# A two-layer hybrid decoder trunk on one core: where the second layer's memory keys, values and attention are made, and which engine makes some low parts

### Which function is being tuned?

```python
def memory_attention(q_mem, mem_k, mem_v):
    qh = q_mem.reshape(B, S, MEM_HEADS, MEM_HEAD_DIM)
    s = jnp.einsum('bshd,bmhd->bhsm', qh, mem_k).astype(jnp.float32) * (MEM_HEAD_DIM ** -0.5)
    p = jax.nn.softmax(s, axis=-1)
    return jnp.einsum('bhsm,bmhd->bshd', p, mem_v).reshape(B, S, MEM_WIDTH)

# inside diff_attention, for each block of 128 queries: n = 0, 1 are its two score maps
    s = jnp.einsum('nbhqd,nbhkd->nbhqk', qb, kb) * scale
    s = jnp.where(k_pos[None, :] <= q_pos[:, None], s + bias, -jnp.inf)
    p = jax.nn.softmax(s, axis=-1)
    o = jnp.einsum('bhqk,bhkd->bhqd', p[0] - lam * p[1], vh[:, :, :end])

mem_n = rmsnorm(mem, mem_norm_g)
for i in range(2):
    hn = rmsnorm(h, norm_mix_g[i])
    kv = (mem_n @ w_mem_kv[i]).reshape(B, MEM_LEN, 2, MEM_HEADS, MEM_HEAD_DIM)
    proj = hn @ (w_in_a if i == 0 else w_in_b)     # ends in q_mem
    tok = rglru_mixer(...) if i == 0 else diff_attention(...)
    mo = memory_attention(q_mem, kv[:, :, 0], kv[:, :, 1])
    h = h + jnp.concatenate([tok, mo], axis=-1) @ w_out[i]
    h = h + hier_moe(rmsnorm(h, norm_ffn_g[i]), ...)   # 16 experts, 2 for each token
return rmsnorm(h, final_norm_g)
```

### What does the change do?

It does five things.

1. `second_kv` and the ScalarE copies that belong to it leave the routing of layer 0. They now stand behind the last expert of layer 0, and the experts' small tiles move from `memT` to a part of `hnT`, so that `memT` lives through the experts. The bias rows, which lay there, keep two buffers in place of six.
2. The two units for `second_kv` are loaded behind the expert weights, with only the first unit of the next projection beside them; the second and third follow once the memory's units are used.
3. The eight memory steps of layer 1 become steps 24 to 31 of the pipeline of differential attention. Their weights are scaled by GpSimd (before: VectorE), and the turned weights and results use its one bank each (before: two).
4. The low parts of units `QMA`, `OUTA` and the first three of layer 1's projection are made by VectorE and no longer by GpSimd; VectorE's low parts in the recurrence come one chunk later.
5. The high part of unit `OUTA + 2` is made behind the first memory attention, no longer inside it.

```diff
-    return INA + RING <= n < QMA
+    return INA + RING <= n <= OUTA or INB <= n < INB + RING
+def dve_lows(n):
+    return sum(low_by_dve(k) for k in range(INA, n + 1))
...
-        mflat = memT[:, :, :].rearrange("p k m -> p (k m)")
+        mflat = hflat[:, 2304:3840]
...
-        relrows = hflat[:, 1536:1536 + HEADS * REVLEN].rearrange("p (h m) -> p h m", h=HEADS)
+        relrows = hflat[:, 1536:1536 + 2 * REVLEN].rearrange("p (h m) -> p h m", h=2)
...
         MS = len(MSTEPS)
+        ND = len(STEPS)
+        N = ND + MS
         CAT_PAIRS = (HEADS + 2) // 2
...
             load_gain(0)
-            for n in range(OUTA + 3, INB):
-                load_unit(n)
+            load_unit(OUTA + 3)
...
                     sp.dma_start(xs_d[t * P:(t + 1) * P, :], xr[:, t, :]).then_inc(xs_out, 16)
-                sp.wait_ge(unit_used, (INB, UNITS)[L])
+                sp.wait_ge(unit_used, (KV1, UNITS)[L])
                 load_up(L, 2)
...
                     sp.wait_ge(e_up, NE - 1)
-                    for n in range(INB, INB + RING):
+                    for n in range(KV1, KV1 + RING):
                         load_unit(n)
...
                 if L == 0:
-                    for n in range(INB + RING, INB + 6):
+                    for n in range(KV1 + RING, INB + 6):
                         load_unit(n)
...
             for c in range(RB):
-                if c == RB - 3:
-                    low(QMA)
-                if c == RB - 2:
-                    low(OUTA)
                 put_chunk(c)
...
             expert_rows(0)
-            for n in range(INB, INB + RING):
-                low(n)
             overflow_rows(0)
...
             def weights(i):
-                b, hd = STEPS[i]
-                nk, e = (b + 1) * P, E[i % 4]
+                e = E[i % 4]
                 pool.wait_ge(d_rec, i + 1)
+                if i >= ND:
+                    e = e[:, :, 0:MEM]
+                    pool.tensor_tensor(e, e, rec[:, i % 4, :].unsqueeze(2).to_broadcast([P, 2, MEM]), ALU.mult).then_inc(d_p, 1)
+                    return
+                nk = (STEPS[i][0] + 1) * P
                 pool.tensor_tensor(ratio[:, 0:1], rec[:, i % 4, 1:2], rsum[:, i % 4, 0:1], ALU.mult).then_inc(d_ratio, 1)
...
-            for i in range(len(STEPS)):
+            for i in range(N):
                 weights(i)
...
                     low(OUTB + 1)
-            subnorm(NT - 1)
             low_cat(1)
-            pool.wait_ge(m_oev, 2 * MS)
+            pool.wait_ge(d_oev, N)
             low(OUTB + 2)
...
-                    if i == 2 and L == 1:
-                        block_out(NT - 1)
-                        act.wait_ge(d_otev, 2 * NT)
...
-                    if i == 2 + done and L == 0:
-                        high(OUTA + 2)
...
                 def softmax(i):
-                    b, hd = STEPS[i]
-                    s, nk = i % 2, (b + 1) * P
+                    s = i % 2
                     act.wait_ge(d_nmx, i + 1)
+                    if i >= ND:
+                        act.wait_ge(d_pt, i - 3)
+                        for n in range(2):
+                            last = act.activation(E[i % 4][:, n, 0:MEM], bank(2 * s + n)[:, 0:MEM], ACT.Exp,
+                                                  bias=nmx[:, s, n:n + 1], accum_out=rsum[:, i % 4, n:n + 1])
+                        last.then_inc(d_exp, 1)
+                        return
+                    nk = (STEPS[i][0] + 1) * P
                     for n in range(2):
...
                 def turned(i):
-                    b, hd = STEPS[i]
+                    tiles = STEPS[i][0] + 1 if i < ND else 2 * MT
                     s = i % 2
...
                         act.wait_ge(d_o, i - 1)
-                    act.activation(PTs[s][:, 0:b + 1, :], bank(4).rearrange("p (c q) -> p c q", c=4)[:, 0:b + 1, :],
+                    act.activation(PTs[s][:, 0:tiles, :], bank(4).rearrange("p (c q) -> p c q", c=4)[:, 0:tiles, :],
                                    ACT.Copy).then_inc(d_ptev, 1)
                 def result(i):
+                    act.wait_ge(d_o, i + 1)
+                    if i >= ND:
+                        t, hp = MSTEPS[i - ND]
+                        act.activation(cat[:, HEADS + hp, t * P:(t + 1) * P], bank(5)[:, 0:P], ACT.Copy).then_inc(d_oev, 1)
+                        return
                     hd = STEPS[i][1]
-                    act.wait_ge(d_o, i + 1)
                     if hd == 0 and i // HEADS >= 2:
...
-                n = len(STEPS)
+                n = N
                 act.wait_ge(small_in, 32)
...
                 for i in range(n + 3):
-                    if i + 1 < n and i != 1:
+                    if i + 1 < ND and i != 1:
                         far_scores(i + 1)
...
                             block_out((i - 3) // HEADS - 1)
+                    if i >= n:
+                        if i == n:
+                            act.wait_ge(d_otev, 2 * NT)
+                        high_cat(1, i - n)
+                act.wait_ge(d_oev, N)
+                high_cat(1, CAT_PAIRS - 1)
...
                 act.activation(rg_e, rg_e, ACT.Exp).then_inc(r_pexp, 1)
-                if L == 0:
-                    second_kv_job(0)
                 act.wait_ge(r_exp, 2 + 2 * L)
                 act.activation(rdiff, rdiff, ACT.Exp).then_inc(r_pexp, 1)
-                if L == 0:
-                    for j in range(1, 4):
-                        second_kv_job(j)
...
                         relative_bias(e - BIAS_STEP)
+                result(NE - 1)
                 if L == 0:
                     high(INB)
-                result(NE - 1)
+                    for j in range(4):
+                        second_kv_job(j)
...
             memory_attention(0)
+            high(OUTA + 2)
             high(OUTA + 3)
...
             experts_act(0)
+            overflow(0)
+            norm(3, lambda t: act.wait_ge(c_done, t + 1), lambda t: xs[:, t, :])
             for n in range(1, RING):
                 high(INB + n)
-            overflow(0)
-            norm(3, lambda t: act.wait_ge(c_done, t + 1), lambda t: xs[:, t, :])
             skewed_bias()
...
             diff_attention(lambda: store_unit(QMB - INB))
-            memory_attention(1)
             high(OUTB + 3)
...
                                   ALU.subtract).then_inc(up_low[0], 1)
+            def low(n):
+                dve.wait_ge(unit_hi, split_before(n) + 1)
+                dve.tensor_tensor(part(ring_lo, n), part(ring, n), part(ring_hi, n).bitcast(F32), ALU.subtract
+                                  ).then_inc(unit_lo_dve, 1)
...
                         decay(c - 1)
-                    if INA + RING + c < QMA:
-                        n = INA + RING + c
-                        dve.wait_ge(unit_hi, split_before(n) + 1)
-                        dve.tensor_tensor(part(ring_lo, n), part(ring, n), part(ring_hi, n).bitcast(F32), ALU.subtract
-                                          ).then_inc(unit_lo_dve, 1)
+                    if 1 <= c and INA + RING + c - 1 <= OUTA:
+                        low(INA + RING + c - 1)
...
-                        if i == 1 and L == 1:
-                            dve.wait_ge(d_oev, len(STEPS))
...
-                    if i == 1 and L == 1:
-                        squares_of(NT - 1)
...
                 def scores(i):
+                    s = i % 2
+                    S = ps[:, 2 * s:2 * s + 2, :]
+                    dve.wait_ge(d_s, i + 1)
+                    if i >= ND:
+                        dve.wait_ge(d_exp, i - 1)
+                        dve.tensor_reduce(nmx[:, s, :], S[:, :, 0:MEM], AXX, ALU.max, negate=True).then_inc(d_nmx, 1)
+                        return
                     b, hd = STEPS[i]
-                    s, nk = i % 2, (b + 1) * P
+                    nk = (b + 1) * P
                     near = min(nk, NEAR)
                     far = nk - near
-                    S = ps[:, 2 * s:2 * s + 2, :]
-                    dve.wait_ge(d_s, i + 1)
                     if i >= 4:
...
                 def weights(i):
-                    b, hd = STEPS[i]
                     dve.wait_ge(d_exp, i + 1)
...
-                n = len(STEPS)
+                n = N
                 dve.wait_ge(b_mask, 1)
...
             experts_dve(0)
+            low(INB)
             overflow(0)
             norm(3, hnT, "mix1", lambda t: combine(0, t))
+            for n in range(INB + 1, INB + RING):
+                low(n)
             diff_attention()
-            memory_attention(1)
             low_cats(1)
...
-                if L == 0:
-                    pe.wait_ge(a_cat, RB)
-                else:
-                    pe.wait_ge(d_nmx, len(STEPS))
+                pe.wait_ge(a_cat, RB)
...
-                    if i == 1 and L == 1:
-                        pe.wait_ge(d_ptev, len(STEPS))
-                        pe.wait_ge(d_oev, len(STEPS))
...
-                    if i == 2 and L == 1:
-                        turn_out(NT - 1)
```

(73 more changed lines are left out.)

### Where does the old version spend its time?

One profiled execution on the slowest core, in us unless ns is written; L12 is line 12 of the kernel. 1 busy time (PEld: TensorE's weight loads), 2 busy tenths in 40 slices (PEclk: granted clock), 3 DMA queues, 4 the chain that ended last, 5 costly groups with the idle time before them and its releaser, 6 DMA issues.

```text
span 999.9 us, 10377 instructions
## 1 busy us (share of the span) xinstructions
PE 833.0 (83%) x3928; PEld 605.3 (61%) x3928; DVE 452.6 (45%) x651; ACT 471.7 (47%) x694; POOL 417.9 (42%) x257
## 2 busy tenths in 40 slices
PE   4899996699779999994399999875899389999970
PEld 3666654478567667662277897553578267676740
DVE  1657788634525545331700002755624545554416
ACT  4436656732135666553412224875623146565621
POOL 2510022233035766655414332785341146767531
PEclk8999997799989999997599999976899689999995
DMA  7222225112548999957125322000011759999826
GB/s 284 85 85 91 76 84 186 49 64 85 211 157 301 340 373 356 362 204 301 57 74 213 109 100 77 9 1 1 22 43 56 267 194 341 354 371 361 312 89 241
DMA packets 35667, 174.58 MB, mean 175 GB/s; under 512 B 8320, under 2 KB 10016, under 8 KB 19360
## 3 DMA queue, kind: packets, MB, share of 16 engines
q1 hardware_dynamic: 23600, 152.10, 41.2%
q0 software_dynamic: 9984, 19.13, 5.4%
q10 hardware_dynamic: 2032, 2.67, 0.8%
HBM read 164.82 MB, written 24.25 MB: 189 GB/s over the span
## 4 chain that ended last, share of the span: by engine, by line
PE 61%; DVE 13%; ACT 9%; DMA 6%; POOL 5%; issue 5%; SPq 1%; DVEq 0%; POOLq 0%; ACTq 0%; PEldq 0%
PE ps L1512 28%; PE ps L1806 18%; PE ps L1707 7%; DMA ring<-in_units 4%; PE ps L1768 3%; POOL ring_low L493 2%; ACT ring_high L721 2%; DVE arena L1139 2%; DMA arena<-expert_rows 1%; DVE h L1390 1%; PE ps L1525 1%; ACT L797 1%; DVE arena L1166 1%; PE ps L1662 1%; POOL hnT_low L505 1%
## 5 line engine op out<-in xcount | busy, mean ns | idle before, releaser
L493 POOL TENSOR_TENSOR ring_low<-ring,ring_high 128x2048 fp32r<-128x2048 f32 (+1 forms) x22 | 97.3, 4428 | 120.9 <-ACT ring_high L721 96.5
L1512 PE MATMUL ps<-expw,memT 128*128 128x512 f32 x256 | 115.3, 593 | 0.6 <-ACT memT L947 0.6
L1512 PE MATMUL ps<-expw_low,ring_high 128*96 128x512 f32 (+1 forms) x256 | 105.6, 412 | 7.7 <-issue 3.7
L1512 PE MATMUL ps<-hnT_low,ring_high 128*96 128x512 f32 (+1 forms) x256 | 100.7, 393 | 0.0
L1512 PE MATMUL ps<-expw_low,ring_low 128*96 128x512 f32 (+1 forms) x256 | 100.7, 393 | 0.0
L721 ACT ACTIVATE ring_high<-ring 128x2048 fp32r<-128x2048 f32 (+1 forms) x27 | 48.1, 1785 | 80.7 <-DMA ring<-in_units 80.3
L1806 PE MATMUL ps<-ring_high,arena_low 128*128 128x512 f32 x240 | 81.9, 410 | 2.9 <-DVE arena_low L1316 2.9
L537 POOL TENSOR_TENSOR expw_low<-expw,arena_low 128x2048 fp32r<-128x2048 f32 x12 | 61.8, 5153 | 38.8 <-ACT arena_low L701 38.8
L1512 PEld LDWEIGHTS ps<-expw,memT 128*128 128x128 f32 x256 | 46.3, 190 | 47.4 <-issue 47.2
L1806 PE MATMUL ps<-expw_low,arena_low 128*128 128x512 f32 x176 | 71.4, 406 | 0.0
L1806 PE MATMUL ps<-arena_low 128*128 128x512 f32 x192 | 65.2, 412 | 4.7 <-DVE arena_low L1316 4.7
(11 more groups left out here) (258 smaller groups left out, 1899.4 us busy)
## 6 DMA issues: line engine op xcount, KB each, us to landing
expw<-in_experts SPq DMA_DIRECT2D x76, 1024.0 KB, 9.9
ring<-in_units SPq DMA_DIRECT2D x31, 1024.0 KB, 5.0
ring<-in_experts SPq DMA_DIRECT2D x20, 1024.0 KB, 8.0
arena<-expert_rows SPq DMA_DIRECT2D x16, 512.0 KB, 7.0
xs_rows<-arena SPq DMA_DIRECT2D x8, 512.0 KB, 11.9
h<-in_x SPq DMA_DIRECT2D x4, 512.0 KB, 10.2
out<-xs_all SPq DMA_DIRECT2D x4, 512.0 KB, 2.6
bias_rows<-hnT ACTq DMA_DIRECT2D x6, 192.0 KB, 6.1
```

Of the source, the lines that this page charges most:

```text
L493: pool.tensor_tensor(part(ring_lo, n), part(ring, n), part(ring_hi, n).bitcast(F32), ALU.subtract).then_inc(unit_lo, 1)
L1512: ins = mm(dst, lhsT, rhs, start=(k == 0), stop=(k == len(pairs) - 1))
```

### What were the times without the change?

| what | value |
|---|---|
| median of three runs | 1000.45 us (997.8 to 1001.48) |
| time of the profiled execution | 1001.62 us |
| span of the profiled execution | 999.9 us |
| busy: TensorE (PE), VectorE (DVE), ScalarE (ACT), GpSimd (POOL) | 833.0, 452.6, 471.7, 417.9 us |
| share of TensorE in the chain that ended last | 61% |
| granted TensorE clock, 460 to 486 us | 0.57 of full |
| last product of layer 0's experts ends / first transpose of the next norm begins | 461.6 / 485.6 us |
| a `combine` operation (DVE h L1390) on the second tile | 1.29 us |
| first operation of `conv` (DVE arena L1139) at 136.78 and 152.83 us in the chain | 5.32 and 4.91 us |
| POOL subtracting one whole unit (L493) | 4428 ns |
| DVE subtracting one half of an expert's weights, of a unit's size (L1096) | 2745 ns |

### What happened to the run time?

The kernel now needs 2.8% less time.

| what | before | after |
|---|---|---|
| median of the runs | 1000.97 us (4 runs) | 972.6 us (4 runs, 971.43 to 973.97) |
| ratio | | 0.9723, 95% interval 0.9697 to 0.9749 |
| time / span of the profiled execution | 1001.62 / 999.9 us | 971.43 / 969.7 us |
| busy: PE, DVE, ACT, POOL | 833.0, 452.6, 471.7, 417.9 us | 828.7, 440.8, 471.4, 405.8 us |
| share of TensorE in the chain that ended last | 61% | 71% |

The kernel got 28 us faster; 981 us was forecast, with 974 to 990 as the range. No engine lost much work: TensorE is busy 4.3 us less and the span is 30.2 us shorter, so waits went. Cut at the same events of both chains, the two spans compare as follows.

A forecast was written before the change was run, and what follows sets the result against it. TensorE was taken to set the pace where it has products, the change acting in the gaps between them. Gains of 6.3 + 6 + 1 + 4 + 1 + 1.5 = 19.8 us gave 981 us, range 974 to 990.

The forecast's parts named there:

- the term for the recurrence: Recurrence: two VectorE stalls of about 5 us go, two subtractions of 2.7 us come; 1 us gained.
- the term behind the experts: TensorE's idle stretch behind layer 0's experts: three low parts leave GpSimd, freeing VectorE's first addition; about 6 us gained.
- The stalls in the recurrence: Recurrence: two VectorE stalls of about 5 us, which the period hardly showed, so their removal counted little.
- Routing of layer 0: Last logits to first expert product: without four memory products 7.0 us less, minus about 0.7 for colder TensorE; 6.3 us.
- the memory products just fit: Behind the experts: products and copies need about 17 us, ending near 478, before transposes start near 479.6.
- The extra microsecond that a warmer TensorE was to give: Behind layer 0's experts: a warmer TensorE may give 1 us more.
- Memory steps of layer 1: First memory scores to output projection, 27.1 us: in the pipeline the steps start without the drain; 4 us gained.
- The high part taken out of the first memory attention: First memory attention: taking the high part out of it gives 1.5 us.
- The strongest way to a slower kernel: Half-clock memory products delay the norm by 12, recurrence stretches 5, merged pipeline 8 slower: 1006 us; chance of slower 0.02.

### Why the prediction fell short

The change made the kernel 28 us faster, 1000.97 to 972.6 us (ratio 0.9723, interval 0.9697 to 0.9749); 981 us had been forecast, with a range of 974 to 990. The direction was right, and the gains lay in the five places that the forecast named. Their sizes did not all hold. What failed is the term for the recurrence, which was put at 1 us and gave 11.4 of the 30.2 us between the two profiled executions; the term behind the experts was more than twice too large.

**The recurrence, forecast 1 us, measured 11.4: the main cause.** The forecast priced only that GpSimd's two whole-unit subtractions would stop holding VectorE off. It gave no price to the other half of the same edit, that VectorE makes the low part of a weight unit one chunk later. That half was the larger. VectorE sat idle 21.9 us ahead of five low parts until ScalarE's high part was there; ScalarE made it behind a tanh that waited for VectorE; and the scan stood behind the low part. The two engines took turns around a unit that TensorE needed only in a later chunk. With the later place alone, put into the kernel before, the kernel took 993.3 us (ratio 0.9940) and the recurrence 101.9 us in place of 109.2. With the old place put back into the kernel after, it took 985.8 us in place of 972.6 and the recurrence 109.7 in place of 97.8. Of the gain, up to 1.6 us can be the difference of one load: two traces with the same recurrence program differ by that much (109.2 and 107.6 us).

**The stalls in the recurrence: a misreading.** The forecast knew two stalled convolutions, of 5.32 and 4.91 us, and priced them low because the period of a chunk hardly showed them. The period was the same for another reason. In the kernel before, the chunks with a low part on VectorE took 14.4 us, because of the loop between the two engines. The two chunks with a stall had no such low part and took 15.3 and 14.9 us. The one chunk with neither took 10.7 us. So the stalls were not hidden; two different delays were about equally long. This is also why the two parts of the edit are not a sum. Moved to VectorE at the old place, the two low parts gave nothing (109.7 us), as the loop then came into their two chunks, which took 15.4 us each. With the later place they gave 4.1 us (101.9 to 97.8). Put back on GpSimd they made the median of the kernel after 3 us longer, 975.6 us, and the recurrence 101.9 us again.

The Trainium skill, page "SBUF — State Buffer", section "Who interferes with whom", says that a VectorE instruction with two SBUF inputs, or in a two-port mode, and a GpSimd instruction that reads SBUF exclude each other, and that the later one waits. By that rule the trace agrees: with GpSimd subtracting a unit from 128.42 us on, the convolution's first operation, begun at 128.84, took 4.45 us against 0.55 without.

**Routing of layer 0, forecast 6.3 us, measured 6.0.** The four memory products held up the first expert, and layer 1's routing, which has none, was the right measure: the stretch fell from 29.96 to 22.69 us. The first two experts then took 1.3 us more, where 0.7 had been set for a TensorE at a lower clock. The granted clock was 0.77 in place of 0.82 in the two experts, and 0.68 in place of 0.90 from the last logits to the third expert. This term was not tested by a run of its own.

**Behind the experts, forecast 6 + 1 us, measured 2.9.** The forecast said that the long first addition (7.25 us against 1.29) was VectorE held off by GpSimd's three subtractions. That was right: with these three on VectorE in the kernel before it took 1.28 us and the stretch was 5.5 us shorter, the kernel 995.6 us (ratio 0.9959). The step that failed is "the memory products just fit". It compared the end of the copies with the first transposes. ScalarE copies each product out, and its next work in program order is the norm's squares, which began 4.2 us ahead of the transposes; the last copy came at 457.87 us and the first tile was ready at 454.5, so the norm began 4.5 us late. Without the memory products (the second layer then uses the first's keys and values) the squares began at 454.35, but the projection only 2.3 us earlier in its stretch, as the second tile's rows landed at 454.75 and stand ahead of the first tile's mean square. About 1 us of that was paid back: the first unit took 13.63 us at a granted clock of 0.81, against 12.61 at 0.88 with the memory products. The extra microsecond that a warmer TensorE was to give against the kernel before did not show: that unit took 12.54 us there, also at 0.88.

**Memory steps of layer 1, forecast 4 us, measured 6.3.** The mechanism was right and the size too small. The forecast counted from the first memory scores to the output projection, 27.1 us in the kernel before. That stretch did not get shorter but longer, 30.3 us. The whole gain came ahead of it: the first scores stand 76.6 us behind the first score of differential attention in place of 86.0, as they run while the last steps of differential attention drain. Taken out of the pipeline again, they made the kernel 979.3 us in place of 972.6, and the first scores stood at 87.8 us.

**The high part taken out of the first memory attention, forecast 1.5 us, measured 2.4.** The stretch took 29.1 to 30.1 us in the three kernels where ScalarE makes this high part inside, and 27.6 in five with it outside. It was not run by itself.

**The strongest way to a slower kernel did not come about.** It had the memory products at half clock. They took 3.6 to 3.7 us each, right behind the experts' products and at a granted clock of 1.00 (441.6 to 457.9 us).

### What carries over to other kernels?

When an edit moves an instruction in an engine's program, read what that engine waits for at the old place (the waits view, by producer) before pricing the instruction's own time: here the wait was 21.9 us and the five instructions 8.8. Look for two engines that wait for each other by turns, and move the work that nobody needs yet behind the work that is due. A period that is the same with and without a stall does not show that the stall is hidden: look for another delay in the chunks without it, and for a chunk that has neither. When work is put into an engine's idle stretch, check every engine that touches it, in program order: the products fitted TensorE's gap, and their copies held up ScalarE.

### What did the runs show of the hardware?

GpSimd's instructions one behind another can hold VectorE off for longer than one of them. In the kernel before three whole-unit subtractions ran from 464.35 for 13.41 us, by GpSimd's timeline:

```profile
464.35 13.41 POOL L493 TENSOR_TENSOR ring_low<-ring,ring_high 128x2048 fp32r<-128x2048 f32 x3
```

VectorE's addition began at 471.61, inside the second of the three, and took 7.25 us, to 478.86, one microsecond after the third had ended. It did not get in between the second and the third. That VectorE is refused at that border is read from these times, not tested.

A low part of 128x2048 took VectorE 2.29 us where nothing disturbed it, not the 2.7 us of the forecast, against 4.5 us on GpSimd. The Trainium skill, page "VectorE: DVE Perf Modes", section "The TRN2 errata — SBUF-src ops pay a fixed extra latency per instruction", gives (N + 151) / 0.96 ns for a float32 addition of two tensors; for N = 2048 that is 2291 ns, and the trace agrees, for a subtraction, with 2.29 us.
